# Bidirectional encoder block on eight cores: half of the last attention pass's query and key projections made inside that pass

## The diff under test

During pass 10 only the first half of pass 11's projections is made (tiles 0 to 3 of q and of k), one part in every second block. The other half (tiles 4 to 7) is made in pass 11 itself, one part in each of its blocks 0 to 15. At its start pass 11 waits for four tiles instead of eight, and before blocks 16, 20, 24 and 28 for one more. The evictions follow. Passes 0 to 9 are as before, and the number of matmuls and evictions does not change.

```diff
                     for n in range(NSEQ):
                         g = seq[n][1]
                         bl = blocks_of(g)
-                        e.wait_ge(q_a, 8 * (n + 1))
-                        e.wait_ge(k_v, 8 * (n + 1))
+                        last = n == NSEQ - 1
+                        e.wait_ge(q_a, 8 * n + (4 if last else 8))
+                        e.wait_ge(k_v, 8 * n + (4 if last else 8))
                         for i in range(len(bl) + LAG):
+                            if last and i % 4 == 0 and 16 <= i < 32:
+                                e.wait_ge(q_a, 8 * n + i // 4 + 1)
+                                e.wait_ge(k_v, 8 * n + i // 4 + 1)
                             if i < len(bl):
                                 front(n, g, bl[i][0], bl[i][1], B0[n] + i)
-                            if i < 32 and n + 1 < NSEQ:
+                            if i < 32 and n + 2 < NSEQ:
                                 proj_part(n + 1, i)
+                            if i < 32 and n + 2 == NSEQ and i % 2 == 0:
+                                proj_part(n + 1, i // 2)
+                            if last and i < 16:
+                                proj_part(n, 16 + i)
...
+                            if n + 2 < NSEQ and i % 4 == 2 and i < 32:
+                                q_evict(n + 1, i // 4)
+                            if n + 2 == NSEQ and i % 8 == 4 and i < 32:
+                                q_evict(n + 1, i // 8)
+                            if n + 1 == NSEQ and i % 4 == 2 and i < 16:
+                                q_evict(n, 4 + i // 4)
                             if n + 1 < NSEQ:
-                                if i % 4 == 2 and i < 32:
-                                    q_evict(n + 1, i // 4)
...
+                            if n + 2 < NSEQ and i % 4 == 0 and 4 <= i <= 32:
+                                k_evict(n + 1, i // 4 - 1)
+                            if n + 2 == NSEQ and i % 8 == 0 and 8 <= i <= 32:
+                                k_evict(n + 1, i // 8 - 1)
+                            if n + 1 == NSEQ and i % 4 == 0 and 4 <= i <= 16:
+                                k_evict(n, 3 + i // 4)
                             if n + 1 < NSEQ:
-                                if i % 4 == 0 and 4 <= i <= 32:
-                                    k_evict(n + 1, i // 4 - 1)
```

## What the kernel has to compute

```python
u = rms_norm(h, norm_mix_g[l])
proj = u @ w_in[l]
conv_a, conv_gate, q, k, v, gate_logits = jnp.split(proj, split_idx, axis=-1)
...
for g, (window, dilation) in enumerate(((128, 1), (512, 4), (2048, 16))):
    hs = slice(g * 8, (g + 1) * 8)
    # query t attends to t + j*dilation, |j*dilation| <= window/2, with ALiBi
    o, lse = dilated_window_attention(q[:, :, hs], k[:, :, hs], v[:, :, hs],
                                      window, dilation, slopes[hs])
    outs.append(o); lses.append(lse)
mix_w = jax.nn.softmax(jnp.stack(lses, axis=0), axis=0)
attn = jnp.sum(mix_w[..., None] * jnp.stack(outs, axis=0).astype(jnp.float32), axis=0)
attn_out = attn.reshape(B, S, SLOT_WIDTH) @ w_attn_out[l]
```

## The kernel as it stood

| | us |
|---|---|
| time, median of 3 runs | 2907.23 (2906.32 to 2956.66) |
| the profiled execution | 2904.2 |
| span of its slowest core (core 5) | 2902.7 |
| PE busy | 2535.9 (87%) |
| VectorE busy | 1401.7 (48%) |
| ScalarE busy | 1237.5 (43%) |
| matmuls of the projections, line 832, x1536 | 406.3 |

### Its profile

The page is one execution under the profiler, slowest core; times in us unless marked ns, Lnnn a source line. Parts: engine busy times, 40 slices in busy tenths (PEclk is TensorE's granted clock), DMA queues, the critical chain, the costliest instruction groups (busy, mean ns, idle before and its releaser), DMA issues. The chain is left out here.

```text
span 2902.7 us, 40499 instructions; the slowest of 8 cores (2891.7 to 2902.7 us)
## 1 busy us (share of the span) xinstructions
PE 2535.9 (87%) x13480; PEld 1227.5 (42%) x13480; DVE 1401.7 (48%) x1832; ACT 1237.5 (43%) x1698; POOL 253.1 (9%) x361
## 2 busy tenths in 40 slices
PE   4679998656998988979796399979999999979998
PEld 2336675333443433434342144434444444434444
DVE  2231222114441365655656144458888988852222
ACT  2221222212432656566565222226777777741111
POOL 4330000000001000000000133321000000000000
PEclk8999999877999999999996699999999999989999
DMA  7640124333111321322230645446312222145553
GB/s 152 159 133 18 31 32 71 65 68 98 62 59 46 49 31 37 37 32 36 28 47 1 145 145 160 160 120 116 77 52 59 57 60 59 51 146 193 176 181 125
DMA packets 294330, 244.80 MB, mean 84 GB/s; under 512 B 197344, under 2 KB 245600, under 8 KB 292576
## 3 DMA queue, kind: packets, MB, share of 16 engines
q1 hardware_dynamic: 277808, 201.18, 24.8%
q0 software_dynamic: 16320, 41.03, 9.2%
HBM read 192.27 MB, written 90.51 MB: 97 GB/s over the span
## 5 line engine op out<-in xcount | busy, mean ns | idle before, releaser
L34 PE MATMUL ps<-t_uT,t_wua 128*128 128x512 bf16 x1408 | 320.3, 381 | 6.0 <-DMA t_wua<-w_ua 6.0
L34 PE MATMUL ps<-t_wd,t_actt 128*128 128x512 bf16 x1408 | 305.6, 380 | 19.0 <-DMA t_actt<-act_scr 19.0
L34 PE MATMUL ps<-t_uT,t_wuv 128*128 128x512 bf16 x1408 | 318.3, 379 | 0.0
L959 ACT ACTIVATE t_pT<-ps 128x512 bf16<-128x512 f32 (+1 forms) x404 | 229.3, 577 | 162.4 <-PE ps L845 159.9
L1372 DVE SCALAR_TENSOR_TENSOR t_cv<-t_uv,t_vecs,t_cv 128x1024 f32<-128x1024 bf16 (+2 forms) x176 | 226.2, 1285 | 53.7 <-ACT t_cv L1361 44.1
L1372 DVE SCALAR_TENSOR_TENSOR t_ca<-t_ua,t_vecs,t_ca 128x1024 f32<-128x1024 bf16 (+2 forms) x176 | 225.7, 1283 | 14.5 <-ACT t_ca L1353 5.3
L832 PE MATMUL ps<-t_uT,t_wk 128*128 128x512 bf16 x768 | 198.6, 383 | 23.3 <-DVE t_kT L1016 23.3
L832 PE MATMUL ps<-t_uT,t_wq 128*128 128x512 bf16 x768 | 207.7, 397 | 10.7 <-DMA t_wq<-w_q 10.5
L34 PEld LDWEIGHTS ps<-t_wd,t_actt 128*128 128x128 bf16 x1408 | 138.1, 98 | 186.5 <-issue 21.6
L34 PEld LDWEIGHTS ps<-t_uT,t_wua 128*128 128x128 bf16 x1408 | 138.2, 98 | 173.7 <-issue 8.9
L34 PEld LDWEIGHTS ps<-t_uT,t_wuv 128*128 128x128 bf16 x1408 | 137.8, 98 | 166.1
(11 more groups left out here) (130 smaller groups left out, 3699.1 us busy)
## 6 DMA issues: line engine op xcount, KB each, us to landing
t_xt<-x SPq DMA_DIRECT2D x64, 512.0 KB, 4.1
t_actt<-act_scr SPq DMA_DIRECT2D x14, 1408.0 KB, 11.2
h_scr<-t_hT SPq DMA_DIRECT2D x32, 512.0 KB, 5.0
t_ht<-h_scr SPq DMA_DIRECT2D x32, 512.0 KB, 4.0
out<-t_ot SPq DMA_DIRECT2D x32, 512.0 KB, 2.8
act_scr<-t_ab SPq DMA_DIRECT2D x22, 512.2 KB, 2.7
act_scr<-t_ab SPq DMA_DIRECT2D x22, 511.8 KB, 3.5
v_scr<-t_z SPq DMA_DIRECT2D x32, 260.0 KB, 2.3
```

The costliest lines, as they stand in the source:

```text
L34: ins = e.matmul(out, lhsT=lhsT, rhs=rhs, start=(i == 0), stop=(i == n - 1))
L959: e.activation(out=cap(pT[u % NPT][0:KP, 0:1], [[N, 2], [1, N]]), in_=cap(ps[0:KP, bks[0] * 512: bks[0] * 512 + 1], [[512, 2], [1, N]]), f ...
```

## Expected

The prediction took TensorE to limit pass 10 and a ScalarE and VectorE chain through the normalisation to pace pass 11. It summed 2907.2 - 8.5 + 4.7 = 2903.4 us and predicted 2903.5 us, range 2895 to 2909.

## Measured

Run time stayed within half a per cent, down by 0.3%.

The changed kernel takes 2902.81 us (median of 13 runs, lowest 2897.51) beside 2909.95 us of the kernel before (13 runs); the ratio is 0.997, with a 95% interval of 0.9957 to 0.9983. On 2907 us that is 8.7 us less (4.9 to 12.5). The ratio is taken over fast runs alone (2897.5 to 2905.1 us for the changed kernel), since in some runs of either kernel the cores of a die show a lower granted clock and the time is longer, while the two medians are over all 13. The profiled execution took 2898.0 us, its slowest core (core 6) spans 2896.5 us.

What follows compares the result with a forecast made beforehand.

Steps and rivals of the forecast that it cites:

- The saving: Pass 10: taking out 16 of 32 parts, together 16.5 us of matmuls, was to give back 8.5 us.
- the estimate that only half of 16.5 us of matmul time would return: Pass 10: not all of the 16 removed parts' matmul time comes back; half returns, put at 8.5 us.
- a reason for half: Pass 10: every second block still holds a part, so not all of the 16.5 us comes back.
- The other reason given for half: Pass 10: with four key evictions fewer, VectorE alone still needs about 30 of the 47 us.
- The cost: Pass 11: 16 parts and their evictions add 4.7 us, 3.2 us for four turns and about 1.5 us before them.
- A turn with parts: Pass 11, first four turns: 8.09 us each as in pass 8, 0.79 us more than without, 3.2 us for four.
- That stretch: Pass 11, blocks before the first normalisation: no slack like that of the turns, so about 1.5 us more.
- The fear that TensorE's granted clock would fall to 0.50 in pass 10: Pass 10: the 16 remaining parts would cost 1.03 us more each, taking back the gain, about 2912 us; no chance given.
- the higher clock pay for part of the projections: Pass 11: projections hide mostly in idle TensorE time, and the higher clock pays for part of them; no separate size.

## Review

### Why the prediction was right, and which of its terms were mis-sized

**The main cause.** The forecast was a small gain, 3.7 us, from a relief of pass 10 that outweighs a cost in pass 11. (A part is four of a projection's matmuls; pass 10 is the last pass but one of attention and made all 32 parts for pass 11, the last; a turn is four blocks of pass 11 with one normalisation behind them.) That is what happened, with 8.7 us (4.9 to 12.5) instead. TensorE was the limit of pass 10 with 32 parts of projection in it (busy 46.7 of 50.3 us), and taking half of them out shortened the pass by 13.8 us; on the profiled cores TensorE's busy time in it fell by 13.9 us and the pass by 13.6. The same parts, put into pass 11, lengthened it by 5.5 us. Each half was run alone: with pass 10 relieved and the parts of pass 11 left out the kernel took 0.9952 of the time before (0.9935 to 0.997), with all parts kept in pass 10 and half made once more in pass 11 it took 1.0022 (1.0011 to 1.0032). -13.8 and +5.5 us make the -8.3 us that the two passes lost together. That the time of 2902.8 us lies 0.7 us from the 2903.5 us forecast is chance: the kernel before took 2910.0 us in the same series and not the 2907.2 us that the forecast started from, and the fall itself was more than twice the one forecast.

**The saving was mis-sized: 8.5 us forecast, 13.8 us measured.** The step that failed is the estimate that only half of 16.5 us of matmul time would return (half is 8.25 us; 8.5 was written). Two numbers in it were off. A part costs less than its share of the busy column: the page's row of the key projections gives 198.6/768 = 0.259 us for one matmul, 1.03 us for four, but TensorE's timeline starts the next product 0.87 us after a part begins (kernel after, core 6):

```profile
1526.17 1.04 PE L832 MATMUL ps<-t_uT,t_wq 128*128 128x512 bf16 x4
1527.04 0.22 PE L881 MATMUL ps<-t_pT,t_vb 128*128 128x128 bf16 x1
```

And then nearly all of it returned, not half: 13.85 us / 16 = 0.87 us for each part, 0.216 us for each matmul. That one block in two still holds a part, which the forecast named as a reason for half, did not matter. Since the pass fell by as much as TensorE's busy time, it had been paced by the sum of TensorE's work and not by its longest blocks. The Trainium skill, in "TensorE: Matmul & The Clock Gate", section "Back-to-back issue gap", gives N/2.4 + 2.5 ns between starts of isolated matmuls at the full clock, which makes 215.8 ns for 512 columns, and about 131 ns in a stream with weight loads. This case's 0.216 us, in such a stream, agrees with the first and not with the second. Its "Perfetto Trace Analysis", section "Identifying the Most-Contended Engine", warns that the busy share of matmuls does not tell how near TensorE is to its peak, because pipelined ones look smaller in the trace. For the price of a part the busy column misleads here too, but the other way: it says 1.03 us for a part that holds the queue for 0.87 us.

**Why not more than half.** The other reason given for half, that VectorE alone needs about 30 of the 47 us read, did not argue for half: it leaves room for all of the 16.5 us. As a floor it held. With the change TensorE is busy 32.8 and VectorE 32.0 of 36.7 us, and neither alone is the limit. With 8 parts fewer in pass 10 it took 35.5 us on six cores (34.7 on two), with none 35.0 us, so the next 8 parts are worth 0.12 us each (0.22 on two cores) and not 0.87. The clock has a share in that: with 8 parts it was 0.89 on the six cores and 0.95 on the two faster ones, and TensorE's busy time fell by 4.7 us where 8 parts at 0.87 us make 6.9. With VectorE's additions in pass 10 written to consecutive columns (the wrong ones), which took 5.4 us off its busy time, the changed kernel's pass 10 took 33.9 us. The same cheaper additions took 2.8 us off pass 10 in the kernel before as well, so a limit that passed from TensorE to VectorE is not shown. What is shown is that the room for TensorE's relief ends close to the half that the change takes; how much of that is VectorE's work, how much the lower clock and how much the order of the blocks stays open.

**The cost was right in sum and wrong in its parts: 4.7 us forecast, 5.5 us measured.** A turn with parts was forecast from pass 8 at 0.79 us more than one without, and is 8.08 to 8.09 us against 7.30 us. But only two turns hold four parts, not four, since 7 of the 16 parts lie ahead of the first normalisation. That stretch was forecast at +1.5 us and grew by 4.1 us, from 8.3 to 12.4 us. There the blocks come 0.87 us apart without parts, and TensorE has no long wait in which to hide one: with the parts it is busy 11.9 of 12.4 us. In a turn the wait for the logarithm, the exponential and the write of `at` hides most of four.

**The clock.** The fear that TensorE's granted clock would fall to 0.50 in pass 10 did not come true with 16 parts: it was 0.97. With fewer it fell, to 0.89 with 8 parts (0.95 on two cores) and 0.55 with none. The rise in pass 11, from 0.50 to 0.95 and 1.00 in the stretches with parts, is no source of the gain: without the parts pass 11 runs at 0.50 and is 5.5 us shorter. The forecast had the higher clock pay for part of the projections. The only sign of it is the third turn, which holds one part and took 7.15 us at a mean clock of 0.73, against 7.30 us at 0.50 without any; how much it pays in the other turns was not separated.

### What to carry to other kernels

When an engine's work can be moved from a stretch that it limits to one where it idles, price the two ends apart and from their own rows: at the source each piece is worth its start-to-start time in the queue (0.87 us here, not the 1.03 us of the busy column), as long as that engine sets the pace; at the destination it costs what the waits there do not hide (0.79/4 = 0.2 us for a part in a turn with long waits, 4.1/7 = 0.6 us in a stretch without them). Expect the gain to end near the point where a second engine is as busy in the source. Here that was after half of the parts (32.8 and 32.0 us), and moving a quarter more gave 1.0 us and cost 2.2 us; that the second engine is the reason was not shown, since the clock fell too. For a piece that must be placed, count which of the destination's sub-stretches it falls into.

### What the runs showed of the hardware that was not expected

- Pass 10 without any parts held 36 blocks in 35.0 us at a granted clock of 0.55, and with 16 parts as well in 36.5 us at 0.97. At a little over half speed TensorE was busy 27.8 us with the blocks alone, at nearly full speed 32.8 us with blocks and parts: when work was taken from TensorE, its clock went too, to the lower of its two levels, 1.2 instead of 2.4 GHz, for most of the pass.
- An addition into every fourth column of the sum took VectorE 1.09 us and into consecutive columns 0.69 us, for the same 512 elements in float32 (pass 10 of the kernel before, and the same with the additions written to consecutive columns). Two of them back to back took 2.06 and 1.28 us.
